# VectorE's small operations for the spilled rows' list: between the twelfth and thirteenth expert step instead of behind the first

**Trace summary.** The page is one execution under the profiler, slowest core; times in us unless marked ns, Lnnn a source line. Parts: engine busy times, 40 slices in busy tenths (PEclk is TensorE's granted clock), DMA queues, the critical chain, the costliest instruction groups (busy, mean ns, idle before and its releaser), DMA issues.

```text
span 615.2 us, 9361 instructions
## 1 busy us (share of the span) xinstructions
PE 571.8 (93%) x3181; PEld 478.1 (78%) x3181; DVE 500.9 (81%) x569; ACT 357.3 (58%) x377; POOL 200.6 (33%) x219
## 2 busy tenths in 40 slices
PE   3799999999999889899999999999999999869994
PEld 3799987987887677688888888888888888547783
DVE  4768997998654776798999999999999997979576
ACT  6721434335635626667777787777778775623256
POOL 8154863996200011033222222122222312221123
PEclk9799999999999799899999999999999999979998
DMA  9979120116352418699999999999999996780004
GB/s 262 270 218 332 67 71 5 65 44 214 117 180 75 150 35 307 245 316 366 375 383 372 373 398 382 380 388 385 389 350 392 401 344 213 278 301 1 1 2 153
DMA packets 75060, 147.68 MB, mean 240 GB/s; under 512 B 10028, under 2 KB 21900, under 8 KB 74574
## 3 DMA queue, kind: packets, MB, share of 16 engines
q1 hardware_dynamic: 68133, 132.69, 60.9%
q0 software_dynamic: 5008, 9.55, 4.1%
q10 hardware_dynamic: 1888, 5.05, 2.5%
HBM read 141.22 MB, written 14.00 MB: 252 GB/s over the span
## 4 chain that ended last, share of the span: by engine, by line
PE 75%; DVE 11%; DMA 3%; issue 3%; ACT 2%; SPq 2%; POOL 2%; POOLq 0%; DVEq 0%; ACTq 0%
PE pair L2019 20%; PE pair L2021 19%; PE pair L2020 19%; PE pair L2074 9%; PE pair L2038 3%; DVE pair L1471 2%; DVE lo L1417 2%; SPq L525 1%; PE pair L2028 1%; PE pair L2029 1%; DMA raw<-pairs 1%; ACT hi L980 1%; PE pair L2394 1%; DMA two<-in_state_conv 1%; DMA pairs<-wide,conv 1%
## 5 line engine op out<-in xcount | busy, mean ns | idle before, releaser
L1417 DVE TENSOR_TENSOR lo<-raw,hi 128x2048 fp32r<-128x2048 f32 x104 | 235.7, 2290 | 46.2 <-ACT hi L980 45.7
L980 ACT ACTIVATE hi<-raw 128x2048 fp32r<-128x2048 f32 x113 | 214.4, 1915 | 62.3 <-PE pair L2021 37.5
L2019 PE MATMUL pair<-hi,act 128*128 128x512 f32 (+1 forms) x580 | 233.7, 403 | 4.9 <-DVE lo L1417 2.6
L2021 PE MATMUL pair<-hi,act 128*128 128x512 f32 (+1 forms) x580 | 226.7, 391 | 0.0
L2020 PE MATMUL pair<-lo,act 128*128 128x512 f32 (+1 forms) x580 | 226.6, 391 | 0.0
L2019 PEld LDWEIGHTS pair<-hi,act 128*128 128x128 f32 (+1 forms) x580 | 109.7, 189 | 33.1 <-DVE lo L1417 4.5
L2021 PEld LDWEIGHTS pair<-hi,act 128*128 128x128 f32 (+1 forms) x580 | 109.6, 189 | 24.1
L2020 PEld LDWEIGHTS pair<-lo,act 128*128 128x128 f32 (+1 forms) x580 | 109.9, 189 | 21.1
L980 ACT ACTIVATE act<-pair 128x1024 fp32r<-128x1024 f32 (+3 forms) x50 | 37.5, 772 | 65.5 <-PE pair L2038 40.2
L874 POOL DMA_INDIRECT pairs<-two,few x15 | 39.1, 2607 | 102.8 <-DVE two L1750 102.8
L1471 DVE SCALAR_TENSOR_TENSOR pair<-conv,vecs,pair 128x512 f32<-128x512 f32 x104 | 69.6, 748 | 0.0
(11 more groups left out here) (286 smaller groups left out, 550.0 us busy)
## 6 DMA issues: line engine op xcount, KB each, us to landing
raw<-in_w_exp_gate SPq DMA_DIRECT2D x32, 1024.0 KB, 10.4
raw<-in_w_exp_up SPq DMA_DIRECT2D x32, 1024.0 KB, 10.3
raw<-in_w_exp_down SPq DMA_DIRECT2D x32, 1024.0 KB, 11.7
h<-in_x_prompt SPq DMA_DIRECT2D x8, 512.0 KB, 7.3
raw<-in_w_in SPq DMA_DIRECT2D x8, 512.0 KB, 7.4
raw<-in_w_in SPq DMA_DIRECT2D x4, 1024.0 KB, 9.4
raw<-in_w_out SPq DMA_DIRECT2D x4, 1024.0 KB, 8.4
raw<-in_w_ple_gate SPq DMA_DIRECT2D x4, 1024.0 KB, 8.6
```

What stands on the lines that cost most here:

```text
L980: return nc.scalar.activation(out_, in_, ACT.Copy)
L1417: nc.vector.tensor_tensor(lo[:, n % SPLIT, :], raw[:, n % RAW, :], hi[:, n % SPLIT, :].bitcast(F32), ALU.subtract).then_inc(lo_dve, 1)
L2019: mm(out_, x_hi, w_hi, start=start, stop=False)
L2021: return mm(out_, x_lo, w_hi, start=False, stop=stop)
```

**Old kernel.**

| what | value |
|---|---|
| time, median of 3 runs | 614.99 us (614.57 to 617.92) |
| the profiled execution's own time | 616.96 us |
| its span | 615.2 us |
| TensorE (PE) busy | 571.8 us, 93% |
| VectorE (DVE) busy | 500.9 us, 81% |
| ScalarE (ACT) busy | 357.3 us, 58% |
| chain that ended last | PE 75%, DVE 11%, DMA 3%, issue 3% |

**Task.**

```python
def hierarchical_moe(c, w_rg, b_rg, w_re, b_re, w_gate, w_up, w_down):
    ...
    g = jnp.argmax(gl, axis=-1)                      # the group of 4 experts
    ...
    top_v, top_i = lax.top_k(el_g, TOP_K)            # 2 experts of the group
    w = jax.nn.softmax(top_v, axis=-1) * g_w
    ids = g[:, None] * EXPERTS_PER_GROUP + top_i
    combine = jnp.sum(jax.nn.one_hot(ids, N_EXPERTS, dtype=jnp.float32) * w[..., None], axis=1)
    y = jnp.zeros(xf.shape, jnp.float32)
    for e in range(N_EXPERTS):
        h = jax.nn.silu(xf @ w_gate[e]) * (xf @ w_up[e])
        y = y + combine[:, e:e + 1] * (h @ w_down[e]).astype(jnp.float32)
```

**Patch.** The calls of `spill_picks` and `spill_lists` on VectorE and of `spill_list` on TensorE move; the functions themselves stay as they are. With `STEPS` = 16, the loops and calls come out as follows.

| engine | before | after |
|---|---|---|
| VectorE | 0, picks, 1, 2, lists, 3 to 14, last | 0, 1, 2, 3 to 12, picks, 13, lists, 14, last |
| TensorE | 0, 1, list, 2 to 14, last | 0, 1, 2 to 12, list, 13, 14, last |

```diff
             step(0)
-            spill_picks()
             step(1)
             step(2)
+            with v.Fori(0, STEPS - 6) as d:
+                step(3, d)
+            spill_picks()
+            step(STEPS - 3)
             spill_lists()
-            with v.Fori(0, STEPS - 4) as d:
-                step(3, d)
+            step(STEPS - 2)
             last_step(STEPS - 1)
...
             step(1)
+            with pe.Fori(0, STEPS - 5) as d:
+                step(2, d)
             spill_list()
-            with pe.Fori(0, STEPS - 3) as d:
-                step(2, d)
+            step(STEPS - 3)
+            step(STEPS - 2)
             last_step(STEPS - 1)
```

**Forecast.** The prediction took TensorE to bound the kernel in the expert steps, a middle step lasting 17.93 us. From 615.0 it took 4.1 us at the old place and added 6.8 at the new: 617.7 us, range 615.3 to 619.9.

**Effect.** The kernel now needs 0.82% more time.

The changed kernel takes 621.7 us (median of six executions; five of them lie between 620.2 and 622.29 us), the kernel before 615.82 us in the runs beside it. The ratio is 1.0082, with a 95% interval of 1.0059 to 1.0105: slower by 0.8%, about 5.0 us. The sixth execution of the changed kernel took 1156.04 us; it is not in the ratio, no trace of it exists, and its cause stays open. The profiled execution took 621.42 us, with a span of 619.6 us against 615.2.

The account below looks back on a forecast made before the run.

Parts of the forecast that it names:

- the price of the clock's fall: At the new place, the clock falls in TensorE's long wait; slow matmuls cost 1.6 us, at most about 2.5.
- The gain at the old place: Ahead of the second step's splits, TensorE's 2.46 us wait and eight slow matmuls (1.6 us) go: 4.1 us less.
- TensorE would wait 5.5 us for the operations in the new place: TensorE finishes its last transposition at about 449.2, VectorE's operations end near 454.7: a wait of 5.5 us.
- A step bound by TensorE gives nothing back: In the middle step at the new place, none of the 6.8 us cost is recovered.
- The list product's 1.1 us moves and cancels: TensorE's list product leaves the old place and costs the same 1.1 us at the new one, net nothing.

**Why the prediction was right in kind and wrong in size.**

The prediction was 617.7 us, 2.7 us over the 615.0 known then, in a range to 619.9 us; 621.7 us came, a ratio of 1.0082 to the kernel before. It gave slower by over half a per cent 0.41, and staying within it 0.54, so the likelier case was the wrong one. The direction, the place and the wait were foreseen; the step that failed is the price of the clock's fall.

The main cause of the measured outcome is a wait of TensorE for VectorE inside one step. Before, VectorE made the list's input in step 0 and TensorE used it behind step 1. The change put both behind step 12. TensorE, which is ahead of VectorE at the end of a step, reached the list product at 461.7 us of the span and waited 5.36 us there, until VectorE had done its last copy of the step (to 464.4) and the operations (to 467.0). With the list product put two weight units later on TensorE and nothing else altered, the kernel took 615.02 us, ratio 0.9986 to the kernel before; with the operations made one step earlier and nothing else altered, 615.78 us, ratio 1.0002; with them back behind step 0 and the list product left at its new place, 616.59 us, ratio 0.9999. Each time the whole loss was gone.

Point by point:

- *The gain at the old place*, foretold as 4.1 us (a wait of 2.46 us and eight matmuls at the lower clock): right. The next transposition of gathered rows came 4.31 us earlier, the wait was gone and the clock stayed at full.
- *TensorE would wait 5.5 us for the operations in the new place*, because its list product now follows the step of the same number: right, 5.36 us. That the order is what matters, and not VectorE's 2.64 us as such, is shown by the two runs with the list product later and the operations earlier: VectorE did the same work in both, and the loss was gone.
- *A step bound by TensorE gives nothing back*: right. The step lasted 27.45 us instead of 17.93, and the next was no shorter.
- *The clock would fall in the wait and cost 1.6 us, at most about 2.5*: this is the step that failed. The fall was foreseen, but it cost nearly twice what was set down for it. The granted clock was 0.50 both in the list product and in the matmuls behind it. Nine matmuls started 0.43 us apart instead of 0.23, from 469.36 to 473.32 us, 3.96 us for what takes 9 x 0.23 = 2.07: 1.9 us. And the list product itself took 2.38 us, where behind a wait filled with idle products, at the full clock, it took 1.36: 1.0 us. The prediction had left that out, as the product is small. Together 2.9 us. With TensorE kept busy by those idle products through the wait, the whole kernel took 618.71 us, ratio 1.0035, about 2.9 us less than the changed kernel: that is the term, measured alone.
- *The list product's 1.1 us moves and cancels*: wrong, mostly for the same reason. It left the old place as 1.1 us of the chain and came back as 2.38. Of the 1.3 us more, 1.0 is the clock's, as above; the rest is in part (0.16 us) that in the kernel before it began while the transposition ahead of it still ran, and after a wait it has no such overlap. Its rows in the chains of waits of the kernel before and of the kernel after:

```profile
268.82 1.10 PE pair L2418 x10
...
467.05 2.38 PE pair L2420 x10
```

So the new place cost 5.36 + 2.38 + 1.9 = 9.64 us, less the 0.35 us wait for a split that falls away, 9.3; measured by when the transposition of the gathered rows starts in steps 12 and 13 of both kernels, it was 9.52. The prediction had 6.8 + 1.1 = 7.9, 1.6 us too little, 1.3 of it the clock's price (2.9 instead of 1.6). The old place gave back 5.67 us with the list product, where the prediction had 4.1 + 1.1 = 5.2. So the changed kernel was 3.85 us behind in step 13. By its end it was 4.45 us behind: some 0.6 us more was lost in the last part, where the lower clock held for eleven matmuls behind the experts instead of five.

```profile
546.00:550.00 4.00, 4.00 (x15) 3.21 (x14) 2.94 (x3) 1.63 (x3) 0.82 (x2) 0.70 1.04 340
...
550.00:554.00 4.00, 4.00 (x12) 3.13 (x11) 3.00 (x3) 1.63 (x3) 0.82 (x2) 0.50 1.07 348
```

The first of these sums by stretch is of the kernel before, the second of the kernel after; the granted clock was 0.70 and 0.50. No run ties that to the change: in the four runs of the experiments, whose code is the same there, it held for four to nine. The prediction's net of 2.7 us, against 4.45, is short by 1.6 + 0.6 less the 0.5 us that the old place gave more. The rest up to 5.0 us lies within the ratio's interval (3.6 to 6.5 us). And 0.8 us of the distance from 617.7 to 621.7 is the kernel before itself, which took 615.82 us beside the result instead of 615.0.

The prediction's price for slow matmuls rested on the trace's 0.43 us at the low level. The Trainium skill, page "TensorE: Matmul & The Clock Gate", section "Wait — 56ns, not 53.3ns?", gives back-to-back starts of 426.7 ns for 512 columns at 1.2 GHz and 215.7 ns at 2.4 GHz. The first agrees with the 0.43 us here; at full clock the starts here are 0.23 us apart.

**What to carry to other kernels.**

When work moves on one engine, look at who reads its result and how far behind that reader stands: here the engine that ran ahead waited for what the other still had to do of its step, and not for the moved work alone. Leave a step between producer and consumer, or put other ready work of the consumer between; two weight units, 5.45 us of work, were just enough here. And price a wait of TensorE with all that runs at the lower clock behind it, the small product that ends the wait as well.

**What was not expected of the hardware.**

The clock fell in one run after a wait had ended. With the list product two units later TensorE stood still for only 0.93 us behind a small product, started two full-speed matmuls (468.76 and 469.07), and then ran at 0.51 of its clock from 469.3 to 472.7 us:

```profile
469.30:472.70 3.40, 3.40 (x10) 2.62 (x9) 3.40 (x2) 0.00 (x0) 0.00 (x0) 0.51 0.99 348
```

With the operations one step earlier it fell just behind a wait of 2.22 us. A wait of 1.78 us in the first steps of the kernel after, from 244.5 to 246.3, was followed by 1.00 throughout, as its timeline and its sums by stretch show:

```profile
246.30 0.47 PE L2021 MATMUL pair<-hi,act 128*128 128x512 f32 x1 [1.78 <-issue]
...
246.30:255.00 8.70, 8.70 (x37) 6.83 (x38) 8.04 (x5) 7.06 (x6) 0.00 (x0) 1.00 0.67 235
```

So the length of a wait alone did not tell here whether the clock would fall.
